# A two-layer MLP on one Trainium2 core: each 2x2 block product by seven matmul products instead of eight, with its weights summed and split on GpSimd

## The chip, the core and the metric

The kernel runs on one core of a Trainium2 chip. The metric is device time in microseconds (us) from start to end of one execution; lower is better. In the profile, PE is TensorE, DVE is VectorE, ACT is ScalarE, POOL is GpSimd and SP is the engine that here only issues DMAs. PEld is the weight load of a matmul.

## The reference, cut to the part that is changed

Two transformer blocks are computed in float32 on 1024 tokens of width 1024. The first has neighbourhood attention and a gated convolution, the second two causal attentions, a cross attention to a memory, and last the MLP that the change is about:

```python
def _sq_relu_mlp(h, w1, w2):
    a = jax.nn.relu(h @ w1)          # w1: 1024 x 4096
    return (a * a) @ w2              # w2: 4096 x 1024
...
        x = x + _sq_relu_mlp(_rmsnorm(x, g_mlp[l]), w1[l], w2[l])
    return _rmsnorm(x, g_final)
```

## The kernel before

Activations lie feature-major in SBUF: `res` is 8 tiles of 128 features by 1024 tokens. A float32 matrix product is done as three float32r matmuls (128 x 128 weights, 512 token columns into one PSUM bank): every operand is split into a rounded part (`_hi`) and the rest (`_lo`), and hi·hi, hi·lo and lo·hi are summed (weights first). A weight tile of 128 x 1024 (eight 128 x 128 blocks) is 48 matmuls, 6 per block: two token halves, three products.

The weights come as 192 such tiles of 512 KB, `w_stream`. SP loads tile by tile into the two slots of `raw`. POOL turns each into `w_hi` (a cast, L481) and `w_lo` (raw minus `w_hi`, L483), two slots each, and increments `w_split`. PE waits for `w_split` (`tile_ready`), does the 48 matmuls (`project`, L2248, L2250 and L2252 in the profile) and increments `tile_done`, which frees the slot.

The MLP is the last 64 tiles, in four blocks of 8 hidden tiles and 8 output tiles. A hidden tile gives 128 hidden features: DVE takes relu times the norm's factor out of PSUM (L2144), ACT squares (L1315) and rounds to `a_hi` (L1318), DVE makes `a_lo` (L2148). An output tile adds into `res` (L2157). The norm before the MLP, "x3", is folded in: DVE and ACT make `act_hi` and `act_lo` from `res` (L613, L1757), the squares are summed in `acc` (L1730, then matmuls L2276), and the factor is spread to all partitions (L2286). After the last output tile comes the norm "final": squares (L1331, L1344), their sum (L2172, L2199, matmuls L3007), the spread (L3016), the scaling (L2208) and 16 output DMAs.

Every engine has its own queue and does its instructions in the written order; semaphores alone connect them. Around the change the order on an engine is written by hand, so a wait holds up all that is queued behind it.

## Time and profile before

| | |
|---|---|
| time, median of 3 runs (lowest to highest) | 2529.43 us (2523.27 to 2533.08) |
| span of the profiled execution | 2534.1 us |
| PE busy | 2480.9 us, 98% |
| DVE, ACT, POOL busy | 1100.9, 770.4, 725.0 us |
| chain that ended last, by engine | PE 92%, DVE 5%, DMA 1%, ACT 1%, issue 1% |
| 512-column matmuls of the MLP | 3072, of 12476 in all |

The page gives of each engine how long it was busy, and the chain of work that ended last: followed back from the last instruction, at each step to what released it. Of the profiled execution only the span is shown; its own time is not listed apart, and the span is 4.7 us above the median of the runs. A matmul's duration in the rows (0.39 us) overlaps the next one's, so its pace is read from starts and counts.

### The profile page before, as it was taken

What the parts mean: (1) busy time and instruction counts of PE and PEld (TensorE: products, weight loads), DVE (VectorE), ACT (ScalarE), POOL (GpSimd) and SP (SyncE); (2) the same over time, 40 slices, a digit from 0 to 9 for tenths busy, and PEclk for the clock granted to TensorE, in tenths of its full rate; (3) what the DMA queues carried; (4) which work ended last, traced back from release to release, by engine and by line L of the source; (5) the groups of instructions that cost most, each with busy time, mean ns of one, the idle gap of its engine ahead of it and who ended that gap; (6) DMA issues with size and microseconds to landing.
All of it is one profiled execution on the core that took longest, in us unless ns stands there. A gap on an engine that the chain in (4) does not pass through costs nothing.

```text
span 2534.1 us, 33500 instructions
## 1 busy us (share of the span) xinstructions
PE 2480.9 (98%) x12476; PEld 2073.8 (82%) x12476; DVE 1100.9 (43%) x1795; ACT 770.4 (30%) x1332; POOL 725.0 (29%) x464
## 2 busy tenths in 40 slices
PE   7999999999999999999999999999999999999998
PEld 3888878887888888888888888877888888888886
DVE  5756536466465445444455644344421121120224
ACT  4443434343124434434444412232210020110110
POOL 1323222222572222222222233212332333332331
PEclk9999999999999999999999999999999999999999
DMA  9413022224442222122221343112211111111112
GB/s 319 147 53 108 28 95 65 84 69 138 146 160 88 80 68 84 49 73 75 71 69 53 137 174 127 39 59 75 75 42 50 50 50 46 45 50 50 50 50 75
DMA packets 56422, 213.00 MB, mean 84 GB/s; under 512 B 7912, under 2 KB 8168, under 8 KB 51312
## 3 DMA queue, kind: packets, MB, share of 16 engines
q1 hardware_dynamic: 34448, 126.82, 14.8%
q10 hardware_dynamic: 21856, 84.55, 10.3%
q8 instruction: 80, 1.31, 0.2%
q14 instruction: 38, 0.31, 0.0%
HBM read 168.85 MB, written 28.87 MB: 78 GB/s over the span
## 4 chain that ended last, share of the span: by engine, by line
PE 92%; DVE 5%; DMA 1%; ACT 1%; issue 1%; POOL 0%; SPq 0%; DVEq 0%; ACTq 0%; POOLq 0%
PE ps L2248 13%; PE ps L2250 13%; PE ps L2252 13%; PE ps L2232 12%; PE ps L2234 12%; PE ps L2233 12%; PE ps L2701 3%; PE ps L2510 1%; PE ps L2486 1%; PE ps L2798 1%; PE ps L2822 1%; DMA ada<-in_w_ada_dram 1%; PE ps L2847 1%; PE ps L2851 1%; PE ps L2848 1%
## 5 line engine op out<-in xcount | busy, mean ns | idle before, releaser
L481 POOL CAST w_hi<-raw 128x1024 fp32r<-128x1024 f32 x176 | 187.8, 1067 | 1537.0 <-issue 603.2
L2232 PE MATMUL ps<-act_hi,w_hi 128*128 128x512 f32 x1248 | 500.3, 401 | 2.3 <-DVE act_lo L2096 1.1
L2234 PE MATMUL ps<-act_hi,w_lo 128*128 128x512 f32 x1248 | 489.9, 393 | 0.0
L2233 PE MATMUL ps<-act_lo,w_hi 128*128 128x512 f32 x1248 | 488.4, 391 | 0.0
L483 POOL TENSOR_TENSOR w_lo<-raw,w_hi 128x1024 fp32r<-128x1024 f32 x176 | 432.2, 2456 | 14.1
L2248 PE MATMUL ps<-act_hi,w_hi 128*128 128x512 f32 x896 | 351.2, 392 | 6.0 <-DVE act_lo L1399 4.0
L2250 PE MATMUL ps<-act_lo,w_hi 128*128 128x512 f32 x896 | 350.1, 391 | 0.0
L2234 PEld LDWEIGHTS ps<-act_hi,w_lo 128*128 128x128 f32 x1248 | 235.1, 188 | 52.0
L2252 PE MATMUL ps<-act_hi,w_lo 128*128 128x512 f32 x896 | 277.0, 390 | 0.0
L2232 PEld LDWEIGHTS ps<-act_hi,w_hi 128*128 128x128 f32 x1248 | 235.5, 189 | 46.6 <-DVE vct L1563 2.4
L2233 PEld LDWEIGHTS ps<-act_lo,w_hi 128*128 128x128 f32 x1248 | 235.8, 189 | 41.0
L2248 PEld LDWEIGHTS ps<-act_hi,w_hi 128*128 128x128 f32 x896 | 169.0, 189 | 42.6 <-issue 5.7
L2252 PEld LDWEIGHTS ps<-act_hi,w_lo 128*128 128x128 f32 x896 | 168.9, 188 | 35.3
L2250 PEld LDWEIGHTS ps<-act_lo,w_hi 128*128 128x128 f32 x896 | 169.1, 189 | 34.7
L1315 ACT ACTIVATE stage<-stage 128x1024 f32<-128x1024 f32 x32 | 34.0, 1061 | 526.8 <-DVE stage L2144 526.8
L2248 PE MATMUL ps<-a_hi,w_hi 128*128 128x512 f32 x496 | 193.2, 389 | 0.0
L2250 PE MATMUL ps<-a_lo,w_hi 128*128 128x512 f32 x496 | 193.1, 389 | 0.0
L2252 PE MATMUL ps<-a_hi,w_lo 128*128 128x512 f32 x496 | 152.8, 389 | 0.0
L2157 DVE TENSOR_TENSOR res<-ps,res 128x1024 f32 (+1 forms) x31 | 38.0, 1225 | 262.7 <-PE ps L2252 262.7
L2144 DVE SCALAR_TENSOR_TENSOR stage<-ps,sp 128x1024 f32<-128x1024 f32 x32 | 39.2, 1225 | 198.6 <-PE ps L2252 192.8
L2248 PEld LDWEIGHTS ps<-a_hi,w_hi 128*128 128x128 f32 x496 | 93.1, 188 | 19.4
L2252 PEld LDWEIGHTS ps<-a_hi,w_lo 128*128 128x128 f32 x496 | 93.2, 188 | 19.3
(426 smaller groups left out, 3862.2 us busy)
## 6 DMA issues: line engine op xcount, KB each, us to landing
raw<-in_w_stream_dram SPq DMA_DIRECT2D x192, 512.0 KB, 3.3
ada<-in_w_ada_dram SPq DMA_DIRECT2D x4, 2048.0 KB, 18.0
spill<-res ACTq DMA_DIRECT2D x16, 512.0 KB, 5.0
gate_dram<-gate_sb ACTq DMA_DIRECT2D x32, 256.0 KB, 2.0
stage<-spill ACTq DMA_DIRECT2D x16, 512.0 KB, 4.0
rope_sb<-in_rope_dram ACTq DMA_DIRECT2D x4, 1024.0 KB, 5.1
stage<-in_x_t_dram ACTq DMA_DIRECT2D x8, 512.0 KB, 4.4
mkv_dram<-mkv_out ACTq DMA_DIRECT2D x4, 1024.0 KB, 4.2
```

What stands on the lines that cost most here:

```text
L481: nc.gpsimd.tensor_copy(w_hi[:, s, :, :], raw[:, s, :, :]).then_inc(S["w_hi"], 1)
L483: nc.gpsimd.tensor_tensor(w_lo[:, s, :, :], raw[:, s, :, :], w_hi[:, s, :, :].bitcast(F), ALU.subtract).then_inc(S["w_split"], 1)
L1315: nc.scalar.activation(stage[:, s, :], stage[:, s, :], ACT.Square).then_inc(S["a_sq"], 1)
L2144: nc.vector.scalar_tensor_tensor(out=stage[:, s, :], in0=ps[:, 2 * s * BANK:(2 * s + 2) * BANK], scalar=0.0, in1=sp3[:, :], op0=ALU.max, o ...
L2157: nc.vector.tensor_tensor(out, ps[:, (4 + 2 * s) * BANK:(6 + 2 * s) * BANK], out, ALU.add).then_inc(S["mlp_acc"], 1)
L2232: nc.tensor.matmul(out, wh, xh, start=start, stop=False)
L2233: nc.tensor.matmul(out, wh, xl, start=False, stop=False)
L2234: return nc.tensor.matmul(out, wl, xh, start=False, stop=stop)
L2248: nc.tensor.matmul(out, w_hi[:, s, k, :], part(xh, k, c, n), start=(first and k == ks[0]), stop=False)
L2250: nc.tensor.matmul(out, w_hi[:, s, k, :], part(xl, k, c, n), start=False, stop=False)
L2252: last = nc.tensor.matmul(ps[:, b0 * BANK + c:b0 * BANK + c + n], w_lo[:, s, k, :], part(xh, k, c, n), start=False, stop=(whole and k == k ...
L2701: last = nc.tensor.matmul(out[:, c:c + w], qs[:, a, q], k[:, a, c:c + w], start=(k is dkh), stop=(k is dkl))
```

## The change

Both matrix products of the MLP are cut into 2 x 2 blocks (token halves; halves of the contracted features; halves of the output features) and multiplied by the seven-product scheme of Strassen in Winograd's form. The products need sums of weight blocks and sums of activation blocks, and the results are sums of the products. The MLP now has two phases: 16 hidden pairs (n = 0 to 15; all of w1: two weight tiles, four 128-feature blocks of contraction, 256 hidden features), then 32 output steps (m = 0 to 31, n = 16 + m; one tile of w2 each, eight chunks of the contraction times four pairs of output tiles).

- PE: per product i of a pair 12 matmuls, per product of an output step 6: first all with rounded weights (wait for `wv_hi`), then those with low weights (wait for `wv_lo`). Products 4, 5 and 6 are accumulated onto banks that DVE has read (wait for `ev_read`).
- POOL: per pair or step 4 sums of weight blocks (`summed`) and 7 low parts (`low`), 128 x 512 each in a pair and 128 x 256 in a step. No casts: ACT rounds the weights, 7 operations (`w_high`).
- DVE: per pair 5 additions out of PSUM, 4 relus and 4 sums of squared activations (`turned`); per step 7 additions out of PSUM and up to two low parts of activation sets (`set_low`, 128 x 1024), or in the last chunk sums from SBUF.
- The squared activations' seven combinations go to DRAM (`a_dram`, 1.75 MB per pair, DMAs issued by ACT) and come back in phase two as 7 sets of 512 KB for each chunk.
- Ahead of pair 0, DVE and ACT make the seven activation sums and their hi and lo parts out of `res`. The output tiles of the product before (`w_o_mem`) come in the order 0, 4, 1, 5, 2, 6, 3, 7. At the end all of the squares' sum follows the last step.
- The MLP's loops are written out; semaphores of earlier phases are used again under new names (`AGAIN`), with what is left in them (`LEFT`).

```diff
...
-            split_range(T_MLP + 2, 62)
...
+                def summed(i, out, x, y, op):
+                    nc.gpsimd.tensor_tensor(out, x, y, op).then_inc(S["wv_sum"], 1)
+                    pool.wait_ge(S["wv_sum"], LEFT["wv_sum"] + w_sum_count(n, i))
...
+                def low(i, whole):
+                    pool.wait_ge(S["wv_hi"], LEFT["wv_hi"] + 7 * n + i + 1)
+                    nc.gpsimd.tensor_tensor(lo[i], whole, hi[i].bitcast(F), ALU.subtract).then_inc(S["wv_lo"], 1)
...
+                summed(0, s1, a21, a22, ALU.add)
+                low(1, a11)
...
+                summed(2, s2, s1, a11, ALU.subtract)
...
+                    if n >= PAIRS:
+                        pool.wait_ge(S["wv_done"], LEFT["wv_done"] + free + 7)
...
+                    summed(6, late, s2, a12, ALU.subtract)
+                low(0, s1)
...
+                free = 7 * (min(n, PAIRS) - 1 if n < PAIRS + 2 else n - 2)
+                if n:
+                    act.wait_ge(S["wv_done"], LEFT["wv_done"] + free + i + 1)
...
+                nc.scalar.activation(w_slot(W_HI, n, i), whole, ACT.Copy).then_inc(S["wv_hi"], 1)
...
+            for m in range(4 * CHUNKS):
+                q = m // 4
+                if m + 1 < 4 * CHUNKS:
+                    for i in range(3):
+                        w_high(PAIRS + m + 1, i)
+                if q + 1 < CHUNKS:
+                    for j in SETS_AT[m % 4]:
+                        set_high(q + 1, j)
+                if m + 1 < 4 * CHUNKS:
+                    for i in range(3, 7):
+                        w_high(PAIRS + m + 1, i)
...
+                elif step == 2:
+                    dve.wait_ge(S["ev_read"], LEFT["ev_read"] + 5 * n + 2)
+                    dve.wait_ge(S["kept_z"], 32 * n)
+                    if n == 0:
+                        dve.wait_ge(S["rstd_copied"], 1)
+                    nc.vector.tensor_tensor(z22, t_sum, bank(b0 + 3), ALU.subtract).then_inc(S["ev_read"], 1)
...
+            def turned(n):
...
+                dve.wait_ge(S["a_sq"], 4 * n + 4)
+                nc.vector.tensor_tensor(turn1, z11, z12, ALU.subtract).then_inc(S["a_turn"], 1)
...
+                if m == 0:
+                    dve.wait_ge(S["kept_t"], 48 * PAIRS)
+                    dve.wait_ge(S["kept_z"], 32 * PAIRS)
+                    nc.vector.memset(acc3[:, :], 0.0)
+                dve.wait_ge(done, at + 1)
+                nc.vector.tensor_tensor(r22, r22, bank(b0 + 3), ALU.subtract).then_inc(S["ev_read"], 1)
...
+                if final:
+                    dve.wait_ge(S["ev_read"], LEFT["ev_read"] + e + 4)
+                    nc.vector.tensor_tensor(r22, r22, au, ALU.add)
+                    nc.vector.tensor_tensor(r21, r21, au, ALU.add)
+                    nc.vector.tensor_tensor(r12, r12, au, ALU.add)
+                elif q + 1 < CHUNKS:
+                    set_low(q + 1, SETS_AT[o][0])
...
-            def output_tile(b, s, i):
-                tile_ready(16 * b + 2 * i + (T_MLP + 8 + s))
-                pe.wait_ge(S["mlp_acc"], 8 * b + 2 * i + (s + 1))
-                project(s, 4 + 2 * s, a_hi, a_lo, T, ready=lambda k: pe.wait_ge(S["a_lo"], 8 * b + (k + 3))
...
+            def product(n, i, ks, x_hi, x_lo, ready=None):
...
+                pe.wait_ge(S["wv_hi"], LEFT["wv_hi"] + 7 * n + i + 1)
...
+                pe.wait_ge(S["wv_lo"], LEFT["wv_lo"] + w_ready_count(n, i))
+                for k in ks:
+                    w = slice(k * P, (k + 1) * P)
+                    last = nc.tensor.matmul(out, lo[:, w], x_hi(k), start=False, stop=(k == ks[-1]),
+                                            skip_group_check=onto)
...
+            for i in range(7):
+                hidden_product(0, i, first_ready)
+                if i == 1:
+                    sum_squares("x3")
+                if i == 3:
+                    spread("x3")
+            pe.wait_ge(S["rstd_copied"], 1)
...
+                elif i >= 4:
+                    pe.wait_ge(S["ev_read"], LEFT["ev_read"] + EV + 7 * m + (2, 4, 1)[i - 4])
```

POOL's queue is the first place where rows moved: the loop body that split one weight tile before (the last two rows are its second tile).

```order
L481 CAST w_hi<-raw 128x1024
L482 REGISTER_ALU
L483 TENSOR_TENSOR w_lo<-raw,w_hi 128x1024
L481 CAST w_hi<-raw 128x1024
L482 REGISTER_ALU
L483 TENSOR_TENSOR w_lo<-raw,w_hi 128x1024
```

And one output step of the change on POOL (L736 is a sum, L742 a low part; the weights' slots lie in `w_first`, `w_hi`, `w_lo` and `act_lo`, and a name with `_f` is the same place seen as float32):

```order
L736 TENSOR_TENSOR w_first_f<-raw 128x256
L742 TENSOR_TENSOR w_first<-raw,w_first 128x256
L736 TENSOR_TENSOR w_hi_f<-w_first_f,raw 128x256
L736 TENSOR_TENSOR act_lo_f<-w_hi_f,raw 128x256
L742 TENSOR_TENSOR w_first<-w_first_f,w_first 128x256
L736 TENSOR_TENSOR w_lo_f<-raw 128x256
L742 TENSOR_TENSOR w_hi<-w_hi_f,w_hi 128x256
L742 TENSOR_TENSOR w_lo<-w_lo_f,w_lo 128x256
L742 TENSOR_TENSOR w_hi<-raw,w_hi 128x256
L742 TENSOR_TENSOR w_lo<-raw,w_lo 128x256
L742 TENSOR_TENSOR act_lo<-act_lo_f,act_lo 128x256
```

One cast and one tensor_tensor for 48 matmuls became eleven tensor_tensors of a quarter of the size for 42.

On DVE, one output step of the change reads as follows (`sq` is the place of the running sums `au`); before, a step was the single row `L2157 TENSOR_TENSOR res<-ps,res 128x1024`.

```order
L2644 TENSOR_TENSOR res<-res,ps 128x512
L2647 COPY sq<-ps 128x512
L2652 TENSOR_TENSOR sq<-sq,ps 128x512
L2654 TENSOR_TENSOR res<-res,ps 128x512
L2587 TENSOR_TENSOR act_lo<-act_lo_f,act_hi 128x1024
L2663 TENSOR_TENSOR res<-res,ps 128x512
L2667 TENSOR_TENSOR res<-res,ps 128x512
L2587 TENSOR_TENSOR act_lo<-act_lo_f,act_lo 128x1024
L2674 TENSOR_TENSOR res<-res,ps 128x512
```

The seven additions with a bank of `ps` stand between products; the two L2587 rows (`set_low`) have both inputs in SBUF and stand between those additions.

## Rows read from the trace of the kernel before

**Rows 1.** The page: busy us and share of the span by engine.

```profile
PE 2480.9 (98%) x12476; PEld 2073.8 (82%) x12476; DVE 1100.9 (43%) x1795; ACT 770.4 (30%) x1332; POOL 725.0 (29%) x464
```

**Rows 2.** Windows, 1850 to 2500 us: busy us (instructions) of PE, PEld, DVE, ACT, POOL.

```profile
1850.00:2500.00 650.00, 650.00 (x2869) 538.69 (x2868) 122.20 (x97) 70.07 (x66) 206.40 (x120) 1.00 0.14 47
```

**Rows 3.** Timeline of PE where the MLP begins: start us, us, what.

```profile
1823.03 0.50 PE L2248 MATMUL ps<-act_hi,w_hi 128*128 128x512 f32 x1 [0.42 <-DVE act_lo L1757]
...
1825.92 1.84 PE L2276 MATMUL ps<-con,acc 128*128 128x1 f32 x16
...
1830.49 1.95 PE L2286 MATMUL ps<-con,rt 128*128 128x128 f32 x16
```

**Rows 4.** Groups by line and form, POOL: busy, mean ns, idle before.

```profile
L551 POOL TENSOR_SCALAR_AFFINE_SELECT dg<-pb 128x128 f32<-128x128 f32 x64 | 18.3, 293 | 123.8 <-DVE nm L1992 114.4 <-DVE nm L1982 9.3
...
L3181 POOL MEMSET const-bfloat16-1.0<- 128x1 bf16 x1 | 0.1, 102 | 0.0
```

**Rows 5.** Timeline of POOL, one weight tile in the MLP.

```profile
2006.72 1.04 POOL L481 CAST w_hi<-raw 128x1024 fp32r<-128x1024 f32 x1 [7.32 <-PE ps L2252]
2007.84 2.41 POOL L483 TENSOR_TENSOR w_lo<-raw,w_hi 128x1024 fp32r<-128x1024 f32 x1
```

**Rows 6.** Groups by line and form, DVE, 1850 us to the end.

```profile
L2148 DVE TENSOR_TENSOR a_lo<-stage,a_hi 128x1024 f32 x30 | 36.8, 1226 | 75.6 <-ACT a_hi L1318 75.6
...
L2192 DVE TENSOR_TENSOR res<-ps,res 128x512 f32<-128x512 f32 x2 | 1.4, 692 | 4.2 <-PE ps L2234 4.2
...
L2178 DVE MEMSET acc<- 128x1024 f32 x1 | 0.9, 912 | 0.2 <-issue 0.2
```

**Rows 7.** Groups by line and form, ACT, 1580 us to the end.

```profile
L1318 ACT ACTIVATE a_hi<-stage 128x1024 f32 x32 | 34.0, 1062 | 6.4 <-ACT stage L1315 6.4
...
L1276 ACT ACTIVATE mpt_hi<-ps 128x256 fp32r<-128x256 f32 x32 | 12.2, 382 | 49.3 <-PE ps L2946 49.3
...
L1239 ACT ACTIVATE mq_hi<-ps 128x512 fp32r<-128x512 f32 x16 | 9.3, 593 | 12.4 <-PE ps L2252 12.4
```

**Rows 8.** Timeline of DVE at 1447 us, in the merge ahead of w_o.

```profile
1447.80 1.21 DVE L2053 TENSOR_TENSOR stage<-ps,stage 128x1024 f32<-128x1024 f32 x1
1449.05 2.34 DVE L2055 TENSOR_TENSOR stage<-stage 128x1024 f32<-128x1024 f32 x1
```

**Rows 9.** Timeline of POOL in the same stretch.

```profile
1447.90 2.40 POOL L483 TENSOR_TENSOR w_lo<-raw,w_hi 128x1024 fp32r<-128x1024 f32 x1
```

**Rows 10.** Timeline of DVE and then POOL at the MLP's beginning.

```profile
1817.21 1.23 DVE L1747 TENSOR_TENSOR res<-ps,stage 128x1024 f32<-128x1024 f32 x1 [0.57 <-PE ps L2252]
1818.35 5.82 DVE L1757 SCALAR_TENSOR_TENSOR act_lo<-res,vec,act_hi 128x1024 fp32r<-128x1024 f32 x3
...
1818.45 3.44 POOL L483 TENSOR_TENSOR w_lo<-raw,w_hi 128x1024 fp32r<-128x1024 f32 x1
```

**Rows 11.** Timeline of the end: PE, then DVE.

```profile
2518.48 0.39 PE L2234 MATMUL ps<-a_hi,w_lo 128*128 128x512 f32 x1
2518.70 1.05 PE L3016 MATMUL ps<-con,rt 128*128 128x128 f32 x8
...
2521.20 1.05 PE L3007 MATMUL ps<-con,acc 128*128 128x1 f32 x8 [1.44 <-DVE acc L2199]
...
2522.68 8.62 DVE L2208 SCALAR_TENSOR_TENSOR res<-res,vec,ps 128x512 f32<-128x512 f32 x13
```

**Rows 12.** DMA issues: KB each, median us from issue to landing.

```profile
raw<-in_w_stream_dram SPq DMA_DIRECT2D x192, 512.0 KB, 3.3
...
spill<-res ACTq DMA_DIRECT2D x16, 512.0 KB, 5.0
```

**Rows 13.** Timeline of ACT at the MLP's beginning.

```profile
1817.21 2.20 ACT L613 ACTIVATE act_hi<-res,vec 128x1024 fp32r<-128x1024 f32 x2 [1.17 <-PE ps L2252]
...
1822.46 1.28 ACT L594 ACT_TABLE_LOAD   x1
```

More of the change, by code:

```diff
@@ new lines, in program, with base, w_slot @@
+        sp3 = act_lo_f[:, 7, :]
+        u_sum, t_sum, turn1, turn2 = (sq3[:, a, c * BANK:(c + 1) * BANK] for a in range(2) for c in range(2))
+        turn4, w_late = acc3[:, 0:BANK], acc3[:, BANK:T]
+        z11, z12, z21, z22 = (stage[:, a, c * BANK:(c + 1) * BANK] for a in range(2) for c in range(2))
+        def base(n):
+            return 4 * ((n + 1) % 2)
+        def w_slot(places, n, i):
+            return places[i] if n < PAIRS else places[i][:, (n % 2) * 2 * P:(n % 2 + 1) * 2 * P]
@@ L576, in _ @@
+            for n in range(PAIRS + 4 * CHUNKS):
+                pair_weights(n)
         @block.scalar
@@ new lines, in _ @@
+            residual_square("wom", "x3", 0, 3)
+            x_high(1, 3)
+            x_high("g", 3)
+            x_high(0, 3)
+            for i in range(4):
+                w_high(0, i)
+            act.wait_ge(S["act_read"], 2)
+            for i in (3, 4):
+                for j in range(3):
+                    x_high(i, j)
+            x_high(2, 3)
+            residual_square("wom", "x3", 1, 3)
+            x_high(3, 3)
+            x_high(4, 3)
+            w_high(0, 4)
+            w_high(0, 5)
@@ new lines, in _, with squared @@
+            act.wait_ge(S["tile_done"], T_MLP)
+            x_high(5, 0)
+            x_high(5, 1)
+            norm_rms("x3")
+            first_product(0)
+            x_high(5, 2)
+            x_high(5, 3)
+            for j in range(4):
+                x_high(6, j)
+            w_high(0, 6)
+            def squared(n, c):
+                z = (z22, z11, z21, z12)[c]
+                act.wait_ge(S["a_relu"], 4 * n + c + 1)
+                nc.scalar.activation(z, z, ACT.Square).then_inc(S["a_sq"], 1)
@@ new lines, in set_high @@
+            def set_high(q, j):
+                hi, _, whole = SETS[7 * (q % 2) + j]
+                act.wait_ge(S[f"set_in{j}"], LEFT[f"set_in{j}"] + 16 * (q + 1))
+                nc.scalar.activation(hi, whole, ACT.Copy).then_inc(S["set_hi"], 1)
+            for n in range(PAIRS):
+                w_high(n + 1, 0)
+                if n:
+                    turned_kept(n - 1)
+                    first_product(n)
+                w_high(n + 1, 1)
+                if n == PAIRS - 1:
+                    set_high(0, 0)
+                    set_high(0, 1)
+                w_high(n + 1, 2)
+                if n == 0:
+                    act.wait_ge(S["rstd_spread"], NORM["x3"])
+                    nc.scalar.activation(sp3, ps[:, 0:2 * BANK], ACT.Copy).then_inc(S["rstd_copied"], 1)
+                w_high(n + 1, 3)
+                if n == PAIRS - 1:
+                    set_high(0, 2)
+                    set_high(0, 3)
+                squared(n, 0)
+                w_high(n + 1, 4)
+                squared(n, 1)
+                if n == PAIRS - 1:
+                    set_high(0, 4)
+                w_high(n + 1, 5)
+                squared(n, 2)
+                plain_kept(n)
+                if n == PAIRS - 1:
+                    set_high(0, 5)
+                    set_high(0, 6)
+                w_high(n + 1, 6)
+                squared(n, 3)
@@ new lines, in _ @@
+            x_sum(0, 3)
+            x_low(1, 3)
+            x_low(0, 3)
+            for i in (3, 4):
+                for j in range(3):
+                    x_low(i, j)
+            residual_tile("wom", T_WOM, False, 1, 3)
+            x_sum(2, 3)
+            x_sum(3, 3)
+            x_low(2, 3)
+            add_square("wom", "x3", 1, 3)
+            x_low(3, 3)
+            x_low(4, 3)
+            dve.wait_ge(S["tile_done"], T_MLP)
+            x_sum(5, 0)
+            x_sum(5, 1)
+            norm_rstd("x3")
@@ new lines, in set_low @@
+            def set_low(q, j):
+                hi, lo, whole = SETS[7 * (q % 2) + j]
+                dve.wait_ge(S["set_hi"], LEFT["set_hi"] + 7 * q + j + 1)
+                nc.vector.tensor_tensor(lo, whole, hi.bitcast(F), ALU.subtract).then_inc(S["set_lo"], 1)
+            evacuate(0, 0)
+            x_sum(5, 2)
+            x_sum(5, 3)
+            for j in range(4):
+                x_low(5, j)
+            evacuate(0, 1)
+            for j in range(4):
+                x_low(6, j)
+            evacuate(0, 2)
@@ new lines, in _ @@
+            for step in range(3, 6):
+                evacuate(0, step)
+            turned(0)
+            for n in range(1, PAIRS - 1):
+                for step in range(6):
+                    evacuate(n, step)
+                turned(n)
+            n = PAIRS - 1
+            evacuate(n, 0)
+            set_low(0, 0)
+            set_low(0, 1)
+            evacuate(n, 1)
+            evacuate(n, 2)
+            set_low(0, 2)
+            evacuate(n, 3)
+            set_low(0, 3)
+            set_low(0, 4)
```

572 lines of the change are left out of this document (401 added, 171 removed).

## The prediction

> **What bounds the kernel now.** I read the page first: PE is busy 98% of the span [rows 1]. Being busy can hide a slow pace, so next came the windows of the MLP: from 1850 to 2500 us PE is busy all 650 us, in 2869 matmuls, at full granted clock [rows 2]. That is 650/2869 = 0.2266 us each, and the MLP's 3072 make 696 us. The reader is to see that nothing ever makes PE wait there: DVE has 122 us of work in these 650, ACT 70, POOL 206. So the number of matmuls sets the time, and the engines beside PE have room. The change spends that room, and the question is whether there is enough.
>
> **What is removed.** Seven products for eight: 2688 matmuls for 3072, 384 x 0.2266 = 87.0 us less. A pair needs 84 x 0.2266 = 19.03 us of PE, one product of it 2.72; an output step 9.52, one product 1.36. The waits in `product` cost nothing while they are met in time: the output tiles of before also wait, once per block, and lie in the same unbroken stretch [rows 2].
>
> **What POOL has to do for it.** The one long row is 2.41 us for 128 x 1024, and the next operation follows 0.08 us after the one before (2006.72 + 1.04 to 2007.84), with a wait for it in between [rows 5]. No row has a tensor_tensor of 512 or 256 columns. If all time went by columns, they would take 1.20 and 0.60. A fixed part can't be under the 0.10 us of a one-column memset, and the 0.29 of a 128-column select, taken as fixed whole, is its upper end [rows 4]; that gives 1.25 to 1.35 and 0.68 to 0.82. A select of 128 columns surely also spends time on its columns (at 2.3 ns each all of it), so I stay nearer the lower end: fixed 0.13, 1.27 and 0.70 us.
>
> **What DVE has to do, and whom it disturbs.** An operation of 1024 columns takes 1.23 us, of 512 0.69 [rows 6]: per pair 13 x 0.69 = 9.0 of 19.0 us; per output step 7 x 0.69 + 2 x 1.23 = 7.3 of 9.5. It fits, if it runs undisturbed. Two engines side by side at 1447 us show when it does [rows 8, 9]. With an operand in PSUM, L2053 keeps its 1.21 us though POOL's 2.40 us tensor_tensor starts 0.10 us after it. L2055, both inputs in SBUF, starts at 1449.05 and ends at 1451.39: POOL ended at 1450.30, and it took its own 1.09 us after that. The other way round POOL's operation is 3.44 us instead of 2.40, when it starts 0.10 us behind a DVE operation with both inputs in SBUF, and three of those together take 5.82 us [rows 10]. So such a DVE operation and a tensor_tensor of POOL take turns, each for the whole instruction; about 1.04 us for 1024 columns, and half, 0.55, for 512. In the change all of POOL's work is of the one kind. Of DVE's, three relus and the four of `turned` in a pair are of the other (7 x 0.55 = 3.9 us), and `set_low` in a step (7 in four steps: 1.8 us a step). In the kernel before the two meet now and then; here the turns are most of the time.
>
> **Hidden pairs.** POOL's start on pair n+2 needs both tiles in `raw`, the second of which is loaded after the low part of block 5 of pair n+1: 3.3 us landing after the issue [rows 12], and a little for writes of 1.75 MB a pair beside it: 3.7. The cycle is ten operations of 1.35 with their gap, 13.5, two to three turns of DVE inside it, 1.4, and 3.7 of loading: 18.6 us. PE's pair is 19.03, and the low parts are ready some 11 us ahead, so the pairs go at PE's pace. With 1.35 us for 512 columns the cycle is 19.4 and the lead wears off. I book 2 us, 0 to 20.
>
> **Output steps.** POOL: 11 x (0.70 + 0.08) = 8.6 us. Its second operation needs ACT's second rounding, which stands behind ACT's first, and that needs POOL's first: two roundings of about 0.4 (0.38 for 256 columns [rows 7]) and two semaphores, 0.9 us idle. DVE's turns 1.8, a tenth of them in that idle time: 1.7. Together 11.2 us for a step that PE does in 9.52, and more than the 10.88 of the tile that it replaces. POOL becomes the bound of this phase. Its weights lie in two halves and it has a lead of some 7 us at first, since PE stands still at the change of phase (below). The first three steps are covered, the other 25 of the first seven chunks cost 25 x 1.68 - 7 = 35 us. In the last chunk `set_low` is gone, but three sums of 512 and two of 1024 columns from SBUF take its place (3.7 us of turns for 1.8): 13.1 us a step, for about three steps: 10 us. Sum 45 us. Bounds: at 0.68 us 39, at 0.82 82 (11 x 0.12 = 1.3 us a step more, for 28 steps); and 0, if POOL's work and DVE's turns overlap better than I think.
>
> **Three places where PE waits once.** (1) Ahead of pair 0. Between the last tile of w_o_mem and product 6 of pair 0, DVE has about 25 operations with SBUF inputs, POOL five of its own, and then a chain: DVE's sums for set 5, six roundings on ACT, POOL's last low part, its first sum of pair 1, ACT, POOL, POOL, ACT, the copy of the norm's factor (`rstd_copied`, 1.0 us), DVE's `evacuate(0, 2)`, PE. By the durations above DVE's sums of set 5 are done 22 us after the last tile, the six roundings (0.6 each, [rows 7]) at 26, the rest of the chain is 9.5 us: product 6 starts at 35.3. PE would be there at 6 x 2.72 + 2 x 1.7 (the two small matmul groups [rows 3]) = 19.7. That is 15.6 us, against the 0.8 us that PE lost here before (0.42 of it at 1823.03 [rows 3]): 14.8 more, 8 to 18. (2) At the change of phase DVE may not touch the first output bank until the squares of pair 15 are in DRAM: relu and square 3.5 us after pair 15, `turned` with turns to 8.5, the DMAs 4 (spill rows: 5.0 [rows 12]), memset 0.9 [rows 6], two reads 1.4. Product 4 of step 0 starts at 14 instead of 5.4: 8.5 us, 5 to 10. (3) The end. Before, 2518.70 to the end of the span is 15.4 us, with half of the squares' sum done ahead [rows 11]. Now DVE stands, when the last product ends, ahead of two sums of 1.2, one read, three sums of 0.69; then PE, ACT, DVE, PE once, one more round for the second half, and 13 scalings (8.62 [rows 11]): about 20.9 us, 5.5 more, 3 to 8.
>
> **Sum.** -87.0 + 14.8 + 8.5 + 2 + 45 + 5.5 = -11.2 us. It is made against the profiled execution (span 2534.1 us); put on the median of the runs, 2529.4, it gives 2518 us. Nothing else changes: the rounding on ACT (7 x 0.6 + 5 x 0.6 in a pair, 5.0 in a step) lies beside PE, and the table load (1.28 us [rows 13]) stays where ACT waits anyway.
>
> **A rule that speaks against the change.** The Trainium skill's page Perfetto Trace Analysis, section Optimizing Scalar/DVE Operations, warns that work moved between DVE and GpSimd may not help, as they share an SBUF port. By its rule the added work on both would cost its sum and not its larger part; the trace agrees, with 2.34 us for 1.09 [rows 8, 9]. The page GPSIMD Engine Reference, section 3 (Performance versus the Vector engine), gives 4497 ns for a tensor_tensor of 2048 columns. With the 2.41 us for 1024 [rows 5] an estimate from that page has 0.32 us fixed, 0.84 for 256 columns, and the sum would be +32 us; no row here shows an operation of that size.
>
> **The rivals.** A: as above, POOL and the turns bound the output steps at 10.7 to 11.8 us: -28 to +8 us. Chance 0.50. B: PE stays the bound throughout, since POOL's short operations are cheap (0.60) and DVE's turns fall into idle time; then only the three places count: -87 + 14.8 + 8.5 + 5.5 = -58 us, 2471. For it: POOL is busy for 32% of the MLP now. Against it: even 11 x 0.68 + 1.7 is 9.2 without any gap. Chance 0.20. C, slower: POOL's fixed part is the whole 0.29 us. A step takes 12.5 us, the output phase loses 82, the pairs' cycle of 19.4 loses 6: +30 us, 2559. It decides from 11.6 us a step, where the sum is zero (0.74 us an operation). For it: the turns may also cost more than the instruction. Against it: the small rows. Chance 0.25. D: PE's own handovers, where product 5 waits for DVE's read of product 3 with 0.4 us to spare, slip by 0.5 us in every step: +16 us on A. Chance 0.05.
>
> **How the numbers follow.** The likeliest is A at 2518 us; its own range is 2501 to 2538. The three places' and the pairs' bounds and B and C widen it: 2468 to 2562, with a tenth left out at each side. About 0.5%, 12.6 us, is what a measurement of this kernel can tell from no change. Faster by more: all of B and half of A, 0.45. Within: the other half of A, nearly, and a little of C and D, 0.27. Slower by more: 0.28.
>
> **What would show it.** In the trace after: POOL's 256-column operation at 0.70 us and POOL busy or waiting its turn through the output phase; PE idle for the wait on the low weights (released by POOL); output steps at 11 us and pairs at 19.0; `set_low` well over 1.23 us; 15 us of gaps between the last tile of w_o_mem and pair 1, and 8 at the change of phase. If pairs and steps run at 19.0 and 9.5, B holds; if PE waits for DVE and not for POOL, D. Wrong altogether would be a matmul pace other than 0.2266 us.

## The result and the profile after

The changed kernel takes 2579.56 us (median of 4 runs, 2571.16 to 2583.64), the kernel before 2527.3 us in the same session (2523.27 to 2533.08): 52.3 us or 2.0% slower, ratio 1.02, 95% interval 1.0172 to 1.0229. The forecast was 2518 us, with a range of 2468 to 2562.

The page of the changed kernel, PE's share first, to be held against [rows 1]:

```profile
PE 2433.3 (95%) x12092; PEld 2007.8 (78%) x12092; DVE 1414.0 (55%) x2240; ACT 954.6 (37%) x1765; POOL 1066.5 (42%) x868
...
PEclk9999999999999999999999999999799999899998
...
PE 69%; POOL 14%; issue 5%; DVE 5%; DMA 3%; ACT 2%; ACTq 1%; DVEq 0%; POOLq 0%; SPq 0%
```

PE has 384 matmuls less, but only 47.6 us less of busy time, and in a span that is 35.2 us longer. (This execution reached the MLP 13.6 us earlier than that of before, at 1803.5 for 1817.1 us, though the code ahead of it does the same matmuls; from there on it is 48.8 us longer, near the 52.3 of the medians. The profiled executions of e1 and e3, below, have the same code ahead and reach it some 12 us later again, so this difference lies between executions.) The chain that ended last is PE for 69%, no longer for 92%. Windows of the hidden pairs and of the output steps, where before all 650 us were PE's [rows 2] (columns as there, the last three granted clock, share of the DMA engines, GB/s):

```profile
1872.00:2180.00 308.00, 279.78 (x1170) 226.24 (x1169) 157.19 (x181) 94.13 (x166) 216.40 (x154) 0.96 0.38 130
2240.00:2500.00 260.00, 248.02 (x1044) 190.59 (x1043) 161.97 (x218) 99.47 (x210) 231.31 (x268) 1.00 0.39 134
```

In the pairs PE is idle for 28 us of 308, and the granted clock is 0.96 of full speed. The busiest engine beside PE, POOL, is busy 70% of the time there (89% in the output steps). So in the pairs no engine is full; what sets the time is a ring, in which each engine waits for the one before. One such wait, in pair 7 (it begins at 1990.83 and takes 23.7 us; the pairs take about 21 and 23.5 us by turns), in PE's timeline:

```profile
2000.80 1.07 PE L3477 MATMUL ps<-act_hi,w_lo 128*128 128x512 f32 x4
2004.64 0.54 PE L3471 MATMUL ps<-act_hi,w_hi 128*128 128x512 f32 x1 [2.77 <-DVE sq L2540]
2004.98 0.63 PE L3473 MATMUL ps<-act_lo,w_hi 128*128 128x512 f32 x1
```

Product 4 waits for DVE's first addition, and DVE for ACT's copy of product 1 (`first_product`, L1543), though product 1's last matmul was over by 1996.5. ACT's timeline says where the copy stood:

```profile
1994.03 0.62 ACT L1587 ACTIVATE stage<-stage 128x512 f32<-128x512 f32 x1
2001.29 0.63 ACT L1536 ACTIVATE w_first<-w_first_f 128x512 fp32r<-128x512 f32 x1 [6.65 <-POOL w_first_f L736]
2001.32 0.38 ACTq L1598 DMA_DIRECT2D a_dram<-sq  x1
2001.72 0.49 ACTq L1600 DMA_DIRECT2D a_dram<-stage  x1
2002.24 0.85 ACTq L1601 DMA_DIRECT2D a_dram<-acc  x1
2003.19 0.60 ACT L1543 ACTIVATE sq<-ps 128x512 f32<-128x512 f32 x1 [1.27 <-issue]
2003.69 0.62 ACT L1536 ACTIVATE w_first<-raw 128x512 fp32r<-128x512 f32 x1
```

It stood behind `w_high(8, 0)` (L1536, the next pair's first rounding, for which ACT waited 6.65 us) and three DMA issues of 1.7 us. POOL in the same stretch:

```profile
1995.07 1.74 POOL L742 TENSOR_TENSOR act_lo<-acc,act_lo 128x512 fp32r<-128x512 f32 x1
1999.91 1.29 POOL L736 TENSOR_TENSOR w_first_f<-raw 128x512 f32<-128x512 f32 x1 [3.09 <-issue]
2004.45 1.28 POOL L742 TENSOR_TENSOR w_first<-raw,w_first 128x512 fp32r<-128x512 f32 x1 [3.25 <-ACT w_first L1536]
```

POOL is idle for 3.1 us until the raw tiles have landed, does its first sum, and is idle for 3.25 us more, for `w_high(8, 1)`, which needs nothing but the load and stands behind all that on ACT. The ring is: load, POOL, ACT, ACT's DMA issues and copy, ACT, POOL, load.

Below, POOL's lead is how far ahead of PE's need its weights are ready; while there is some, a ring that is too long does not show in PE's pace.

Where the time lies, from the starts of the products' first matmuls (PE's own time is 19.03 us a pair, 9.52 a step, and 3.4 for the two small groups in pair 0):

| place | taken | lost (before) | change | forecast |
|---|---|---|---|---|
| 384 matmuls less | | | -87.0 | -87.0 |
| end of w_o_mem to pair 1 | 55.7 us | 33.3 (0.8) | +32.5 | +14.8 |
| pairs 1 to 15 | 20.5, 12 x 22.5 in the mean, 20.4, 21.2 | 46.8 (0) | +46.8 | +2 |
| step 0 | 31.0 | 21.5 (0) | +21.5 | +8.5 |
| steps 1 to 31 | 27 x 10.41, 4 x 10.78 | 29.0 (0) | +29.0 | +45 |
| last product to the end | 22.7 | 22.7 (15.2) | +7.5 | +5.5 |
| sum | | | +50.3 | -11.2 |

The sum is 1.5 us above the 48.8 by which the two profiled executions differ from this point on. By the same pace the kernel before has that much more than its waits explain, and the table leaves it open.

### The profile page after: what moved, and what is told of

Read it like the earlier page. It is cut to its first block, busy times and chain, and to the rows that moved or that the text cites. A ratio compares the mean times of both kernels' runs of the same rounds, so it can differ in the third digit from the quotient of the medians.

```text
span 2569.3 us, 33862 instructions
## 1 busy us (share of the span) xinstructions
PE 2433.3 (95%) x12092; PEld 2007.8 (78%) x12092; DVE 1414.0 (55%) x2240; ACT 954.6 (37%) x1765; POOL 1066.5 (42%) x868
## 4 chain that ended last, share of the span: by engine, by line
PE 69%; POOL 14%; issue 5%; DVE 5%; DMA 3%; ACT 2%; ACTq 1%; DVEq 0%; POOLq 0%; SPq 0%
PE ps L2714 12%; PE ps L2716 12%; PE ps L2715 12%; PE ps L2730 4%; PE ps L2732 4%; PE ps L2734 4%; POOL w_hi L742 3%; DMA raw<-in_w_stream_dram 3%; PE ps L3183 3%; POOL w_lo L742 2%; POOL w_lo_f L736 2%; PE ps L3477 2%; PE ps L3471 2%; PE ps L3473 2%; POOL w_first L742 2%
## 5 line engine op out<-in xcount | busy, mean ns | idle before, releaser
L632 POOL CAST w_hi<-raw 128x1024 fp32r<-128x1024 f32 x114 | 123.4, 1083 | 1076.5 <-issue 371.4
L2714 PE MATMUL ps<-act_hi,w_hi 128*128 128x512 f32 x1248 | 498.7, 400 | 2.3 <-DVE act_lo L2424 1.1
L2716 PE MATMUL ps<-act_hi,w_lo 128*128 128x512 f32 x1248 | 488.5, 391 | 0.0
L2715 PE MATMUL ps<-act_lo,w_hi 128*128 128x512 f32 x1248 | 486.8, 390 | 0.0
L634 POOL TENSOR_TENSOR w_lo<-raw,w_hi 128x1024 fp32r<-128x1024 f32 x114 | 282.6, 2479 | 9.2
L2716 PEld LDWEIGHTS ps<-act_hi,w_lo 128*128 128x128 f32 x1248 | 234.2, 188 | 52.1
L2714 PEld LDWEIGHTS ps<-act_hi,w_hi 128*128 128x128 f32 x1248 | 234.6, 188 | 46.5 <-DVE vct L1891 2.3
L2715 PEld LDWEIGHTS ps<-act_lo,w_hi 128*128 128x128 f32 x1248 | 234.9, 188 | 40.8
L2730 PE MATMUL ps<-act_hi,w_hi 128*128 128x512 f32 x384 | 151.4, 394 | 5.6 <-DVE act_lo L1727 4.0
L2732 PE MATMUL ps<-act_lo,w_hi 128*128 128x512 f32 x384 | 150.7, 393 | 0.0
L2734 PE MATMUL ps<-act_hi,w_lo 128*128 128x512 f32 x384 | 119.1, 392 | 0.0
L1536 ACT ACTIVATE w_first<-w_first_f 128x256 fp32r<-128x256 f32 (+1 forms) x48 | 23.5, 489 | 223.7 <-POOL w_first_f L736 209.7
L2730 PEld LDWEIGHTS ps<-act_hi,w_hi 128*128 128x128 f32 x384 | 72.9, 190 | 21.9 <-issue 5.8
L3473 PE MATMUL ps<-x_own,w_first 128*128 128x512 f32 x224 | 88.6, 395 | 0.0
L2734 PEld LDWEIGHTS ps<-act_hi,w_lo 128*128 128x128 f32 x384 | 72.7, 189 | 15.4
L2732 PEld LDWEIGHTS ps<-act_lo,w_hi 128*128 128x128 f32 x384 | 72.9, 190 | 15.1
L3471 PE MATMUL ps<-x_own,w_first 128*128 128x512 f32 x192 | 76.4, 398 | 5.5 <-ACT w_first L1536 5.5
L742 POOL TENSOR_TENSOR w_first<-raw,w_first 128x256 fp32r<-128x256 f32 (+1 forms) x48 | 44.5, 927 | 85.7 <-ACT w_first L1536 85.7
L3471 PE MATMUL ps<-x_own,w_hi 128*128 128x512 f32 x128 | 52.7, 411 | 22.1 <-issue 16.6
```

The costliest lines, as they stand in the source:

```text
L632: nc.gpsimd.tensor_copy(w_hi[:, s, :, :], raw[:, s, :, :]).then_inc(S["w_hi"], 1)
L634: nc.gpsimd.tensor_tensor(w_lo[:, s, :, :], raw[:, s, :, :], w_hi[:, s, :, :].bitcast(F), ALU.subtract).then_inc(S["w_split"], 1)
L742: nc.gpsimd.tensor_tensor(lo[i], whole, hi[i].bitcast(F), ALU.subtract).then_inc(S["wv_lo"], 1)
L2714: nc.tensor.matmul(out, wh, xh, start=start, stop=False, skip_group_check=onto)
L2715: nc.tensor.matmul(out, wh, xl, start=False, stop=False, skip_group_check=onto)
L2716: return nc.tensor.matmul(out, wl, xh, start=False, stop=stop, skip_group_check=onto)
```

## The experiments

All are compared with the kernel before; the changed kernel stands at 1.02.

### 1. ScalarE's order in the pairs

Three steps, each with those ahead of it:

```diff
 for n in range(PAIRS):
+    if n: first_product(n)             # e1
+    if n: turned_kept(n - 1)           # e2: here, e1: behind w_high(n + 1, 0)
+    w_high(n + 1, 1)                   # e3: ahead of w_high(n + 1, 0)
     w_high(n + 1, 0)
-    if n:
-        turned_kept(n - 1)
-        first_product(n)
-    w_high(n + 1, 1)
```

> The changed kernel, with one thing moved in ScalarE's order of the hidden pairs: the copy of product 1's sum (first_product) stands ahead of w_high(n+1, 0) instead of behind it and behind three DMA issues. Theory Q (ScalarE's in-order queue holds the copy until the next pair's raw weights have landed and been summed, and TensorE waits for it at product 4): the gap before product 4 of pairs 1 to 14, 1.3 to 3.8 us now with the slower matmuls behind the longest of them, goes. But GpSimd's own cycle is still load 4.7, sum 1.29, 3.25 idle (for w_high(n+1, 1), which still stands behind the DMA issues) and 12.9 of other work, 22.2 us, so if that cycle is what sets the pair the wait only moves to another product: pair 21.5 to 22.2 us, 0 to 10 us off the total of 2579.6. Rival R (only the copy's place is at fault): pair near 19.5 us, 35 us off the total.

> As the run before, and the three DMA issues of turned_kept (0.38, 0.49 and 0.85 us on ScalarE) ahead of w_high(n+1, 0) as well. Theory Q: GpSimd no longer waits 3.25 us for w_high(n+1, 1) but about 0.8 (0.63 for w_high(n+1, 0), 0.63 for w_high(n+1, 1), less the handovers), so its cycle falls to 4.7 + 1.3 + 0.8 + 12.9 = 19.7 us a pair, and the total by about 14 x 2.4 = 34 us, with 2 to 3 us more where the slow clock behind the gaps goes: 2540 to 2548. Rival T (the cycle is set by GpSimd's instructions taking turns with VectorE's and by the load alone): the GpSimd operations grow by what the idle time loses, the pair stays above 21.5 us, and the total falls by less than 10 us.

> As the run before, and ScalarE rounds a11 (w_high(n+1, 1), which needs only the load) ahead of w_high(n+1, 0) (which needs GpSimd's first sum); the waits of GpSimd and TensorE count it so. Theory Q: GpSimd's low(1) finds its operand there when the first sum ends, so its idle time there is 0, the cycle is 4.7 + 1.3 + 12.9 = 18.9 us and TensorE's own 19.03 bounds the pair: pair 19.1 to 19.4 us, total 2530 to 2540. Rival T: pair above 21 us, total above 2568. If only the load were the cause, neither this run nor the one before would change the pair.

Measured: e1 2577.02 us, ratio 1.0169 (1.0152 to 1.0186); e2 2549.86, 1.0077 (1.0057 to 1.0097); e3 2542.61, 1.0037 (1.0017 to 1.0057). Pairs 2 to 13 take 22.52 us in the changed kernel, 21.83 in e1, 19.90 in e2, 19.05 in e3. Theory Q gave 21.5 to 22.2, 19.7, and 19.1 to 19.4. The totals of e2 and e3 are 2 to 3 us above its ranges, but the kernel before was 4.6 us slower in that session (2531.86 for 2527.3), and by the ratios both lie inside. The means of the pairs flatter Q a little. POOL's own ring, from one first sum to the next in pairs 2 to 13, averages 22.3 us in the changed kernel, 22.0 in e1, 20.4 in e2 and 19.5 in e3, where Q had a cycle of 22.2, 19.7 and 18.9 for the three; e2's first pairs take 19.04 on POOL's lead, and its pairs 8 to 13 take 20.56. The rivals R and T are out. The copy alone gives next to nothing, as POOL's ring sets the pair. And POOL's eleven operations of a pair take as long in e3 as in the changed kernel (15.9 and 15.8 us by their means), so the turns with DVE did not grow by what the idle time lost; only the waiting went. POOL in e3:

```profile
1970.49 1.74 POOL L745 TENSOR_TENSOR act_lo<-acc,act_lo 128x512 fp32r<-128x512 f32 x1
1975.03 1.30 POOL L739 TENSOR_TENSOR w_first_f<-raw 128x512 f32<-128x512 f32 x1 [2.80 <-issue]
1976.78 1.29 POOL L745 TENSOR_TENSOR w_first<-raw,w_first 128x512 fp32r<-128x512 f32 x1 [0.46 <-ACT w_first L1539]
```

The wait of 3.25 us is 0.46. The window of the pairs in e3 and in the changed kernel (first e3, then the other):

```profile
1890.00:2130.00 240.00, 239.53 (x1056) 197.78 (x1056) 142.63 (x164) 83.25 (x147) 191.39 (x135) 1.00 0.43 153
```
```profile
1890.00:2130.00 240.00, 216.24 (x906) 174.58 (x905) 122.76 (x141) 74.87 (x132) 170.04 (x120) 0.96 0.37 129
```

PE is busy for 239.5 of 240 us, at full clock, in 1056 matmuls for 906. The operations on every engine are the same ones; 37 us (41 by the ratios) were in their order on one of them.

### 2. VectorE's turns in the output steps

```diff
-                elif q + 1 < CHUNKS:
-                    set_low(q + 1, SETS_AT[o][0])
...
-                if not final and o < 3:
-                    set_low(q + 1, SETS_AT[o][1])
...
+                        nc.scalar.activation(lo, whole, ACT.Copy).then_inc(S["set_lo"], 1)
```

> The changed kernel, but from the second set of activations on the low part of a set is written by ScalarE as a copy of the whole (1.04 us each) and VectorE's subtraction (1.23 us or more, operands in SBUF alone) is left out, so the low parts hold other numbers there. Theory: the output steps of 10.98 us are bound by GpSimd, 11 operations x 0.70 + 0.96 idle + two turns of 1.0 (the operations that overlap VectorE's subtraction take 1.73 instead of 0.73). Without the turns GpSimd needs 8.9 a step and TensorE's 9.5 bounds it: 28 steps x 1.3 = 36 us off, total about 2543. Rival 1 (the chain GpSimd to ScalarE to GpSimd and the waits for the load bound the step, the turns lie in their shade): under 10 us off. Rival 2 (the two engines' turns are the same whatever VectorE works on, its PSUM operations too): GpSimd's operations stay at 0.73 beside the PSUM ones as now, and no run would differ; seen by its mean of one.

The run leaves out the subtraction (ACT writes a copy in its place), so its output is not the MLP's; it is there for its time alone.

Measured: 2552.79 us, 1.0085 (1.0066 to 1.0105), 27 us off (29 by the ratios) where 36 were expected. Steps 1 to 27 take 9.520 us each, PE's own time. The 36 were too many because the changed kernel's first two chunks run at about PE's pace already (steps 4 to 7: 9.52; from step 12 on 10.73). POOL in the changed kernel, at a step's second operation and at its middle, and below it the middle in this run:

```profile
2382.86 0.73 POOL L742 TENSOR_TENSOR w_first<-raw,w_first 128x256 fp32r<-128x256 f32 x1 [0.96 <-ACT w_first L1536]
...
2385.18 0.74 POOL L742 TENSOR_TENSOR w_first<-w_first_f,w_first 128x256 fp32r<-128x256 f32 x1
2385.87 1.73 POOL L736 TENSOR_TENSOR w_lo_f<-raw 128x256 f32<-128x256 f32 x1
2387.68 0.74 POOL L742 TENSOR_TENSOR w_hi<-w_hi_f,w_hi 128x256 fp32r<-128x256 f32 x1
2388.38 1.72 POOL L742 TENSOR_TENSOR w_lo<-w_lo_f,w_lo 128x256 fp32r<-128x256 f32 x1
```
```profile
2387.94 0.73 POOL L742 TENSOR_TENSOR w_first<-w_first_f,w_first 128x256 fp32r<-128x256 f32 x1
2388.64 0.73 POOL L736 TENSOR_TENSOR w_lo_f<-raw 128x256 f32<-128x256 f32 x1
2389.45 0.74 POOL L742 TENSOR_TENSOR w_hi<-w_hi_f,w_hi 128x256 fp32r<-128x256 f32 x1
2390.15 0.74 POOL L742 TENSOR_TENSOR w_lo<-w_lo_f,w_lo 128x256 fp32r<-128x256 f32 x1
```

Two operations of 0.74 us are 1.73 beside DVE's `set_low`; the PSUM additions of DVE, seven a step in both, stretch none. Rivals 1 and 2 are out. One more was not named: e4 also takes `set_low` out of DVE's in-order queue, and in the changed kernel PE's two waits of a steady step are one for POOL and one for DVE:

```profile
2364.97 0.73 PE L3477 MATMUL ps<-act_hi,w_first 128*128 128x512 f32 x2 [0.29 <-POOL w_first L742]
...
2370.35 0.50 PE L3471 MATMUL ps<-act_lo,w_hi 128*128 128x512 f32 x1 [0.47 <-DVE sq L2649]
```

The runs do not bear out that DVE's queue sets the step: from 2350.87 to 2361.85, a whole step, POOL is never idle for longer than 0.1 us but for one 0.96 us like that of the row above, and e5 below leaves `set_low` where it is and still gets seven chunks down to 9.57 us a step.

### 3. The other places, on top of e3

e5 swaps the first two roundings in the output steps too; e6 reorders pair 15 and step 0 on ACT, DVE and POOL; e7 stops an old loop two tiles earlier:

```diff
-                    for i in range(3):
+                    for i in (1, 0, 2):                     # e5
                         w_high(PAIRS + m + 1, i)
...
-                if m == 0:
+                if m == 2:                                  # e6, DVE
                     dve.wait_ge(S["kept_t"], 48 * PAIRS)
...
-            split_range(T_WOM + 2, 8)
+            split_range(T_WOM + 2, 6)                       # e7
```

e9 is all of them with two moves at the start; e8 is e7 with these two alone:

```diff
-            for i in (3, 4):
-                for j in range(3): x_low(i, j)
+            for j in range(3): x_low(3, j)                  # x_low(4, ...) to the end
             residual_tile("wom", T_WOM, False, 1, 3)
...
...
             w_high(0, 6)
+            act.wait_ge(S["rstd_spread"], NORM["x3"])
+            nc.scalar.activation(sp3, ps[:, 0:2 * BANK], ACT.Copy).then_inc(S["rstd_copied"], 1)
```

> The version of the run that swapped w_high (ratio to before 1.0037), with the same swap in the output steps too: ScalarE rounds a11 ahead of the first sum, so that GpSimd's second operation of a step finds its operand. Theory: an output step that GpSimd bounds takes 11 x 0.70 + 2.0 of turns + 0.96 of idle time + gaps, 10.98 us; the 0.96 goes, the step takes 10.0 to 10.1, and as GpSimd's lead lasts longer, the mean of steps 1 to 27 falls from 10.41 to 9.6 to 9.7: 20 us off, ratio 0.995 to 0.997. Rival (the turns with VectorE's set_low grow into the freed time, since VectorE then comes where GpSimd was idle): a step stays above 10.7, under 5 us off, ratio 1.002 to 1.004.

> The version that swapped w_high in the pairs, with the order of pair 15 and step 0 changed: VectorE evacuates and squares of pair 15 ahead of most set_low; ScalarE squares and rounds for step 0 ahead of most set_high; GpSimd's late sum of step 0 (which waits for pair 15's product 6) stands behind low(3); and VectorE waits for the DRAM copies (kept_t, kept_z) and clears acc3 ahead of step 2 instead of step 0. Theory: of the 21 us lost here (16.8 ahead of product 4 of step 0, 4.0 ahead of product 5 of pair 15) most is one chain, late sum on GpSimd, w_high(16, 3), squares, turned, the copies to DRAM, the memset. Without it 3 to 6 us are lost: 15 to 18 us off, ratio 0.997 to 0.998. Rival (the loads of the first set, seven of 512 KB behind one another, bound this place): product 0 to 3 of step 0 then wait for set_lo instead, and under 6 us are gained, ratio above 1.001.

> The version that swapped w_high in the pairs, with GpSimd's loop before the MLP two tiles shorter: split_range(T_WOM + 2, 8) splits the last six tiles of w_o_mem and then, as before the change, the first two tiles of w1 as well, whose casts and low parts nobody reads now. The second of them waits for the last tile of w_o_mem, and the first sum for pair 0 stands behind it. Theory: TensorE's 5.9 us ahead of product 0 and 1.1 us ahead of its low matmuls go, and with the sums of pair 0 earlier some of the 13.0 us ahead of product 2 too: 7 to 12 us off, ratio 0.999 to 1.001. Rival (VectorE's sums and low parts of the activations bound the start, so that the wait moves to product 2, then 18 to 20 us): under 3 us off.

> The version without the unused split (ratio to before 0.9997), with only the two moves at the start of the MLP added: VectorE's residual of w_o_mem's last tile ahead of the low parts of set 4, ScalarE's copy of the norm's factor ahead of the roundings of pair 1. Theory: the run of everything together lost 20.8 us in pair 0 (39.8 for 19.0), this one should too, against 25.9 without the moves, but with an earlier pair 1 GpSimd has less of a lead and the pairs then go at GpSimd's pace, 19.4 for 19.1, which gives back 12 x 0.35 = 4 us: ratio 0.998 to 1.000, no difference that can be told. Rival (the moves are worth their 5 us and the pace of the pairs in the other run comes from elsewhere): pairs at 19.1, ratio 0.996 to 0.998.

> All of them together, and two more moves at the start: VectorE's residual of the last tile ahead of the low parts of set 4 (product 2 waits for it), and ScalarE's copy of the norm's factor ahead of the roundings of pair 1. Theory (every loss found so far is a place in an in-order queue, and they add): pairs 19.05 each, steps 9.7, the change of phase 3 to 6 us, the start of pair 0 12 to 20 us instead of 33.5: 20 + 16 + 17 = 53 us less than the version that swapped, ratio 0.980 to 0.986, faster than the kernel before. Rival (the losses share one cause, VectorE and GpSimd taking turns, which no order removes, so that what one move gives the next takes back): ratio 0.993 or more.

Measured:

| | us | ratio (interval) | pair 0 | pairs 2-13 | pair 15 + step 0 | steps 1-27 |
|---|---|---|---|---|---|---|
| changed kernel | 2579.56 | 1.02 (1.0172-1.0229) | 50.0 | 22.52 | 52.2 | 10.41 |
| e3 | 2542.61 | 1.0037 (1.0017-1.0057) | 49.6 | 19.05 | 55.7 | 10.41 |
| e5 | 2516.33 | 0.9934 (0.9911-0.9958) | 49.3 | 19.09 | 56.8 | 9.57 |
| e6 | 2523.21 | 0.9979 (0.9963-0.9996) | 49.7 | 19.07 | 38.4 | 10.61 |
| e7 | 2527.68 | 0.9997 (0.9978-1.0015) | 44.9 | 19.09 | 57.2 | 10.41 |
| e8 | 2532.99 | 1.0005 (0.9990-1.0020) | 39.8 | 19.35 | 56.4 | 10.41 |
| e9 | 2486.57 | 0.9844 (0.9809-0.9879) | 39.8 | 19.46 | 41.5 | 9.63 |

e5 gained 26 us, more than the 20 expected. A step on POOL is 10.1 us there, still over PE's 9.52, with two `set_low` (9.8 in the mean of a chunk), but the lead that POOL has from the change of phase now lasts to about step 24 (steps 4 to 23 take 9.52 us). It is the smallest edit of all. e6 took 17.3 us out of pair 15 and step 0, where 15 to 18 were expected in all, and gave 5 back, since POOL starts the steps with less of a lead (10.61 for 10.41): a wait that PE has for another reason is time in which the late engine catches up. Its rival is not quite out: 9.8 us of loss remain where 3 to 6 were expected (13.0 in e9), and PE's waits there are now 5.6 us ahead of product 3, for `set_low`, and 2.3 ahead of product 4. POOL in e3, at this place:

```profile
2163.17 0.73 POOL L739 TENSOR_TENSOR act_lo_f<-w_hi_f,raw 128x256 f32<-128x256 f32 x1 [11.23 <-PE ps L3480]
```

For 11.23 us POOL waited with its late sum for pair 15's product 6, and behind it stood a sum that ACT wanted, and behind that on ACT the squares of pair 15. e7 is worth 10 us (7 to 12 expected): the last cast and subtraction of an unread tile, in the changed kernel:

```profile
1803.81 1.04 POOL L632 CAST w_hi<-raw 128x1024 fp32r<-128x1024 f32 x1 [7.35 <-issue]
1804.92 2.34 POOL L634 TENSOR_TENSOR w_lo<-raw,w_hi 128x1024 fp32r<-128x1024 f32 x1
1807.22 1.26 POOL L736 TENSOR_TENSOR w_first_f<-raw 128x512 f32<-128x512 f32 x1
```

It waits for the last tile of w_o_mem, and PE's first product of the MLP for the sum behind it. e8 took 5.1 us out of pair 0 and the pairs gave 4 back: no difference in the total, as expected. It also says why e9's pairs take 19.46 us and not the 19.05 expected. POOL's ring is 19.4 us in e9 and 19.5 in e3; in e3 a longer wait in pair 0 gave POOL a lead that hid it almost to the end (pair 14 takes 19.81), in e8 and e9 it shows from the start. In e9 the ratios of e5, e6 and e7 against e3 add up (0.984), and it is 1.6% faster than the kernel before. The rival of one common cause is out.

### 4. The load in POOL's ring

e10 moves two low parts ahead of two others on POOL, in the pairs and in the output steps (not in the first of either), so that the raw tiles come free earlier; e11 does so in the pairs alone and moves ACT's roundings with them:

```diff
-                low(2, s2); low(3, s3); low(4, a12); low(5, a22)
+                low(4, a12); low(5, a22); low(2, s2); low(3, s3)    # e10, e11
...
-                w_high(n + 1, 3); squared(n, 0); w_high(n + 1, 4); squared(n, 1); w_high(n + 1, 5)
+                squared(n, 0); w_high(n + 1, 4); w_high(n + 1, 5); squared(n, 1); w_high(n + 1, 3)   # e11
```

> The version with everything (ratio 0.9844, pairs 2 to 13 at 19.46 us), with GpSimd's low(4) and low(5), which free the two raw tiles, ahead of low(2) and low(3). Theory (the load of 512 KB stands in GpSimd's cycle: 3.6 us idle between low(6) and the first sum of the next pair, 10 x 1.3 + turns + 3.6 = 19.0): three operations instead of one lie beside the load, the idle time falls to about 1 us, the cycle to 16.5, TensorE's 19.03 bounds the pairs again, the small gaps ahead of product 4 go: 5 to 7 us off, ratio 0.981 to 0.983. Rival (TensorE waits for the low parts of products 2 and 3 instead, which now come 2.6 us later): a gap ahead of the low matmuls of product 2 in each pair and no gain, ratio 0.984 or more.

> The version with everything (ratio 0.9844), with low(4) and low(5) ahead of low(2) and low(3) in the pairs alone, and ScalarE's roundings in the same order: w_high(4) and w_high(5) ahead of w_high(3), which waits for GpSimd's third sum. The run before this one, which moved GpSimd's order alone, had GpSimd idle for 1.9 us ahead of low(4), for ScalarE's w_high(4) behind w_high(3), and a pair of 19.95. Theory (again the other engine's queue): GpSimd finds low(4)'s operand there, is idle only for 1.5 us of the load, needs 17 to 18 us a pair, TensorE's 19.03 bounds the pairs: 19.05 to 19.15 each for 19.46, steps 9.63 as before: 5 to 7 us off, ratio 0.981 to 0.983. Rival (pair time does not hang on GpSimd's cycle here but on VectorE's and ScalarE's chain to the copy for product 4): gap of 0.4 to 0.8 us ahead of product 4 stays, ratio 0.984 or more.

Measured: e10 2523.59 us, 0.9973 (0.996 to 0.9987), by the ratios 33 us slower than e9 where 5 to 7 less were expected (pairs 1 to 15 took 301.8 us for 292.5, most of the rest is in the output steps); e11 2481.26 us, 0.981 (0.9779 to 0.9841). The load did come earlier in e10, but neither theory nor rival had this, in POOL's timeline of a pair:

```profile
2006.63 1.74 POOL L739 TENSOR_TENSOR w_lo_f<-raw 128x512 f32<-128x512 f32 x1
2010.27 1.30 POOL L745 TENSOR_TENSOR w_hi<-raw,w_hi 128x512 fp32r<-128x512 f32 x1 [1.91 <-ACT w_hi L1544]
...
2018.96 1.28 POOL L739 TENSOR_TENSOR w_first_f<-raw 128x512 f32<-128x512 f32 x1 [1.49 <-issue]
```

low(4) needs `w_high(4)`, which stood on ACT behind `w_high(3)`, which needs the sum of 2006.63. low(2) had covered this trip over ACT; now nothing did. The wait for the load is 1.5 us, the new one 1.9, and the pair 19.95. In an output step, where the load was hidden anyway, the new wait is 0.96 us, all loss (10.30 for 9.63), and PE waits 0.8 us for product 2's low weights in three steps of four, which is what the rival had said of the pairs. e11 moves ACT's order along, and the pairs 2 to 15 take 19.04 us each, PE's own time. In the pairs, then, the same move costs 9.3 us with POOL's order alone and gains 5.4 with ACT's along. Whether the 0.003 between e9 and e11 is more than chance, the intervals don't tell; the 5.4 us are read from the pairs of one profiled execution each.

## Why the prediction was wrong

**The removed matmuls** (-87.0) were right: 0.2266 us each, in every undisturbed stretch.

**Hidden pairs** is the step that failed. The forecast had a cycle of 18.6 us under PE's 19.03, "so the pairs go at PE's pace", and booked 2 us; the pairs cost 46.8. POOL's ring was 22.3 us long. Its parts were sized closely: POOL's operation of 512 columns 1.29 us (forecast 1.27), the turns about 1.6 a pair (1.4), the load 4.5 in the median (3.7). Together they are the smaller part of the miss: without the waits for ACT the ring is 19.4 to 19.5 us (e9, e3), 0.4 over PE's pair, which in fifteen pairs is 6 us and lies in the forecast's own bounds of 0 to 20. What was left out is what ACT's order puts between them: 3.25 us of waiting for a rounding whose operand had landed. I had summed POOL's instructions as if each operand were there, and had spoken of ACT's work only as lying "beside PE". For the output steps I had counted just this trip over ACT (0.9 us; it is 0.96). The gaps' second price was not seen either: the matmuls behind a gap of 2.77 us run at a lower clock (last section).

**Output steps**: POOL-bound, as forecast; 256 columns take 0.74 us undisturbed, and the next operation starts 0.69 to 0.82 us after the one before (forecast 0.78). Steady steps with two `set_low` are 10.98 us, the mean of a chunk 10.73, for a forecast of 11.2. Two sizes were off, both to the good: the lead covered seven steps and not three, since PE stood still for longer than I thought, and the last chunk took 10.8 us a step and not 13.1; why its sums cost less was not tried. Measured are 29.0 us for the 45 booked. The working of the 45 also took the lead off twice, as three covered steps and again as 7 us; with it once, the same prices give some 5 us more. The estimate from the Trainium skill's page GPSIMD Engine Reference, section 3 (Performance versus the Vector engine), 0.84 us for 256 columns, would have been too dear: the trace of the changed kernel has 0.74. The rule of the Trainium skill's page Perfetto Trace Analysis, section Optimizing Scalar/DVE Operations, that the two engines share an SBUF read port, agrees here with DVE's instructions without PSUM (POOL's operation takes 1.73 us beside them and 0.74 in e4, without them); beside DVE's additions out of PSUM POOL's operations keep their 0.74.

**The start** (+14.8, measured +32.5) failed in two ways. First, the chain to product 6 was too short: product 6 starts 51.3 us after w_o_mem's end, and the forecast had 35.3. Second, I counted only the wait ahead of it. PE waited ahead of product 0 as well (5.6 us) and of the sum of squares (9.6 us, then at a low clock):

```profile
1809.19 0.79 PE L3471 MATMUL ps<-x_own,w_first 128*128 128x512 f32 x1 [5.55 <-ACT w_first L1536]
...
1828.81 3.36 PE L2758 MATMUL ps<-con,acc 128*128 128x1 f32 x15 [9.55 <-DVE acc L2058]
...
1854.76 0.80 PE L3471 MATMUL ps<-act_hi,act_lo 128*128 128x512 f32 x1 [6.98 <-DVE stage L2550]
```

10 us of it were the unread splits (e7), a line that the diff does not touch and that changed its meaning with what follows it; with these gone and the two moves of e8, product 6 starts 35.4 us after w_o_mem's end in e9. So the chain had the right length for an order that this kernel did not have. **The change of phase** (+8.5, measured +21.5): the chain ended as forecast, with the copies to DRAM, the memset and two reads, but it began late, behind POOL's late sum, for which POOL waited 8.8 us here; e6 took that out. **The end** (+5.5, measured +7.5) was right in kind; PE waited 4.7 us there for the last squares, and the two groups of eight small matmuls behind it, at a granted clock of 0.51, took 1.84 and 2.08 us for 1.05 each before [rows 11].

So A's mechanism held in the output steps, 16 us cheaper than forecast, and the pairs (44.8), the start (17.7) and the change of phase (13.0) cost 76 us more than forecast. None of my rivals was an in-order queue that carries work of two stages. D, PE's handovers, did not come as a cause: the gap ahead of product 5 in a steady pair is 0, and the 0.47 us that product 4 of a steady output step waits for DVE are there only while POOL is late (none in steps 1 to 27 of e4, none in steps 1 to 23 of e5).

## What to carry to other kernels

When a stage goes round over several engines, sum the ring and not the engines: write for each instruction of it what stands ahead in its queue, work of other stages and DMA issues too. A wait for data of the next stage belongs behind the work that PE waits for now. A fixed order is good only with the other engines' order: moved on POOL alone (e10) it cost the pairs 9 us, moved on both (e11) it gave them 5. And a loop bound that ran over into the next phase has to be read again when that phase changes.
